# Latent attention in a two-layer decoder trunk: transposed value products for two heads at once, query sums of squares in column groups, key scalings moved between chunks

### Which function is being tuned?

```python
def mla_layer(x, pos, past, norm_g, w_in, q_a_norm, kv_a_norm, w_uq, w_uk, w_uv, q_norm, k_norm, w_out):
    ...
    q = rms_norm((rms_norm(cq, q_a_norm) @ w_uq).reshape(B, T, MLA_HEADS, QK_HEAD), q_norm)
    q_nope, q_rope = q[..., :QK_NOPE], rope(q[..., QK_NOPE:], pos)
    c = rms_norm(ckv, kv_a_norm)
    k_nope = jnp.einsum('btc,chd->bthd', c, w_uk)
    krf = kr.astype(f32)
    ssq = jnp.sum(jnp.square(k_nope.astype(f32)), axis=-1) + jnp.sum(krf * krf, axis=-1)[..., None]
    inv_r = lax.rsqrt(ssq / QK_HEAD + EPS)
    ...
        k = jnp.concatenate([k_nope * k_norm[:QK_NOPE], kr_rot], axis=-1) * inv_r[..., None]
        v = jnp.einsum('btc,chv->bthv', c, w_uv)
        o = causal_block_attention(jnp.concatenate([q_nope, q_rope], axis=-1), k, v)
    ...
    y = o.reshape(B, T, MLA_HEADS * V_HEAD).astype(x.dtype) @ w_out
```

### Which lines change?

- Values: the stationary operand is now the value block (128 keys x 64 channels) and the turned probabilities move, 512, 384, 256 and 128 columns for the four key blocks. Two heads write to the two halves of the PSUM partitions in turn. It runs once in two iterations, for a pair of heads.
- Row sums: in the iterations between, TensorE spreads the reciprocals of both heads' row sums over 64 rows each (eight products with the identity moving), and VectorE multiplies them with a copy of the sums that ScalarE made. The transposes of the pairs are gone.
- Query sums of squares: four tiles' squares are kept, and after tiles 4, 8 and 11 eight products with 32 stationary columns write to four groups of partitions. The sums land in other rows, so the root is taken over 128 rows, the turned roots are 128x128 transposes, and the sample roots are gathered by one product. A new constant table is loaded, and the order of the rotated heads in the weights changes.
- Key scalings: three for each of the tiles 6 to 11, each after one of the tile's first three chunks, in place of three after each tile from tile 5 on.

```diff
-            def query_tile(t):
+            def query_tile(t, keys):
...
                     ins = products(2 * p, whi[e][:, ks], wlo[e][:, ks], cqh[:, k, :], cql[:, k, :], k == 0, k == 3)
+                    if k < 3 and k < len(keys):
+                        key_scale(keys[k])
                 ins.then_inc(gemm_ready[p], 1)
 
-            def query_square(t):
-
-                pe.wait_ge(*((tile_taken[t % 2], tq + t // 2 + 1) if t < 4 else (s('q_sq'), t - 3)))
-                if t == 0:
+            def query_squares(e):
+
+                if e == 0:
+                    for p in range(2):
+                        pe.wait_ge(tile_taken[p], tq + 2)
                     pe.wait_ge(s('ln_ready'), R_KEY + 1)
-                sel = const('sel4')[:, t * 16:(t + 1) * 16] if t < 4 else const('headsel')[:, (t - 4) * 16:(t - 3) * 16]
-                both(4, sel, sq[:, t % 2, :], t == 0, t == 11).then_inc(s('qn_mm'), 1)
+                else:
+                    pe.wait_ge(s('q_sq'), 4 * e)
+                for half in range(2):
+                    for g in range(4):
+                        ins = mm(PS[32 * g:32 * g + 32, 4 + half, 0:HALF], qsel[:, 0, 32 * e:32 * e + 32],
+                                 squares[g][:, half * HALF:(half + 1) * HALF], e == 0, e == 2)
+                ins.then_inc(s('qn_mm'), 1)
...
-            keys = 0
             for t in range(12):
-                query_tile(t)
-                if t >= 1:
-                    query_square(t - 1)
+                query_tile(t, range(MH)[3 * (t - 6):3 * (t - 5)] if t >= 6 else ())
+                if t in (4, 8):
+                    query_squares(t // 4 - 1)
                 if 1 <= t <= 4:
                     query_turn(t - 1)
-                if t >= 5:
-                    for h in range(keys, min(keys + 3, MH)):
-                        key_scale(h)
-                    keys = min(keys + 3, MH)
-            query_square(11)
+            query_squares(2)
             pe.wait_ge(s('rinv_ready'), R_Q + 1)
             pe.wait_ge(s('k_ready'), MH)
+            mm(PS[:, 6, 0:NS], qsel[:, 1, :], rq[:, T:TOK])
             for q in range(4):
-                ins = pe.transpose(PS[:, 7, q * 16:(q + 1) * 16], rq[:, q * 128:(q + 1) * 128], ident[0:16, 0:16])
+                ins = pe.transpose(PS[:, 7, q * 128:(q + 1) * 128], rq[:, q * 128:(q + 1) * 128], ident)
             ins.then_inc(s('sample_mm'), 1)
...
-            def values(h):
-
-                pe.wait_ge(s('pt2_taken'), h + 1)
-                pe.wait_ge(s('otm_ready'), h)
-                if h % 2 == 0:
-                    pe.wait_ge(s('omix_ready'), h // 2)
+            SOURCE = ((0, 0), (1, 0), (2, 0), (1, 384))
+
+            def values(m):
+
+                pe.wait_ge(s('pt2_taken'), 2 * m + 2)
+                pe.wait_ge(s('omix_ready'), m)
+                for kb, (e, at_) in enumerate(SOURCE):
+                    w = (4 - kb) * 128
+                    for o in range(2):
+                        h = 2 * m + o
+                        ins = mm(PS[64 * o:64 * o + 64, 6, kb * 128:512], vtok[:, kb, h * VH:(h + 1) * VH],
+                                 ptsb[:, o, e * 512 + at_:e * 512 + at_ + w], kb == 0, kb == 3)
+                ins.then_inc(s('o_mm'), 1)
+
+            def spread_roots(m):
+
+                pe.wait_ge(s('o_taken'), m + 1)
+                pe.wait_ge(s('rden_ready'), 2 * m + 2)
                 for q in range(4):
-                    for kb in range(q + 1):
-                        e, at_ = TURNED[kb, q]
-                        ins = mm(PS[:, 6, q * VH:(q + 1) * VH], ptsb[:, h % 2, e * 512 + at_:e * 512 + at_ + 128],
-                                 vtok[:, kb, h * VH:(h + 1) * VH], kb == 0, kb == q)
+                    for o in range(2):
+                        ins = mm(PS[64 * o:64 * o + 64, 6, q * 128:(q + 1) * 128],
+                                 rden[:, (2 * m + o) % 4, q:q + 1].broadcast_to([128, 64]), ident)
                 ins.then_inc(s('o_mm'), 1)
 
-            def pair_out(m):
-
-                pe.wait_ge(s('otm_ready'), 2 * m + 2)
-                for q in range(4):
-                    ins = pe.transpose(PS[:, 6, q * 128:(q + 1) * 128], otm[:, q, :], ident)
-                ins.then_inc(s('ott_mm'), 1)
...
-                if i >= 4 and i % 2 == 0:
-                    pair_out(i // 2 - 2)
...
-                if i >= 2:
-                    values(i - 2)
-            pair_out(MH // 2 - 1)
+                if i >= 2 and i % 2 == 0:
+                    values(i // 2 - 1)
+                elif i >= 3:
+                    spread_roots((i - 3) // 2)
...
@@ ScalarE
             def probs_out(h):
 
                 act.wait_ge(s('pt2_mm'), h + 1)
-                act.wait_ge(s('o_mm'), max(h - 1, 0))
+                act.wait_ge(s('o_mm'), max(2 * (h // 2) - 1, 0))
...
             def pair_out(m):
 
-                act.wait_ge(s('ott_mm'), m + 1)
-                act.activation(mix[:, m, 0:T], PS[:, 6, :], ACT.Copy).then_inc(s('omix_ready'), 1)
+                act.wait_ge(s('o_mm'), 2 * m + 1)
+                act.wait_ge(s('omix_ready'), m)
+                act.activation(osum, PS[:, 6, :], ACT.Copy).then_inc(s('o_taken'), 1)
...
                 if 1 <= i <= MH:
                     probs_out(i - 1)
-                if i >= 4 and i % 2 == 0:
-                    pair_out(i // 2 - 2)
+                if i >= 3 and i % 2:
+                    pair_out((i - 3) // 2)
...
-            pair_out(MH // 2 - 1)
             out_high(KD - 1)
...
@@ VectorE
-            def values_out(h):
-
-                dve.wait_ge(s('o_mm'), h + 1)
-                dve.wait_ge(s('ott_mm'), h // 2)
-                st(dve.reciprocal(rden[:, :], den[:, h % 3, :]))
-                st.sync()
-                st(tt(otm[:, :, (h % 2) * VH:(h % 2 + 1) * VH], PS[:, 6, 0:256].rearrange("p (q v) -> p q v", v=VH), over(rden[:, :], VH), ALU.mult),
-                   s('otm_ready'))
+            def roots(h):
+
+                dve.wait_ge(s('p_ready'), h + 1)
+                if h >= 4:
+                    dve.wait_ge(s('o_mm'), 2 * (h // 2 - 1))
+                st(dve.reciprocal(rden[:, h % 4, :], den[:, h % 3, :]), s('rden_ready'))
+
+            def pair_scaled(m):
+
+                dve.wait_ge(s('o_mm'), 2 * m + 2)
+                st(tt(mix[:, m, 0:T], osum, PS[:, 6, :], ALU.mult), s('omix_ready'))
...
-                if i >= 2:
-                    values_out(i - 2)
+                if 1 <= i <= MH:
+                    roots(i - 1)
+                if i >= 3 and i % 2:
+                    pair_scaled((i - 3) // 2)
```

More of the change, by code:

```diff
@@ L252, in build @@
         krraw, krg, krt, krsq = (flat(W_PM + (4 + e) * TOK, TOK, 32) for e in range(4))
-        rq = flat(W_PM + 4 * TOK, TOK, 16)
+        rq = flat(W_PM + 4 * TOK, TOK)
         wkr = flat(W_K + 15 * TOK, KD * RD).rearrange("p (k n) -> p k n", n=RD)
@@ L259, in build @@
         rope = by3(flat((2 * KD + 28) * TOK + WORK - 2 * TOK, 2 * TOK))
-        pm, ptsb, otm = flat(W_PM, 1280), flat(W_PT, 2560).rearrange("p (a n) -> p a n", a=2), flat(W_OT, 512).rearrange("p (a n) -> p a n", a=4)
+        squares = (sq[:, 0, :], sq[:, 1, :], flat(W_PM + 5 * TOK, TOK), flat(W_PM + 6 * TOK, TOK))
+        pm, ptsb, osum = flat(W_PM, 1280), flat(W_PT, 2560).rearrange("p (a n) -> p a n", a=2), flat(W_OT, 512)
         ctxt = flat(W_SM, 256).rearrange("p (k h b) -> p k h b", k=2, b=NS)
@@ L264, in build @@
         qa = nc.alloc_sbuf_tensor_at("qa", [128, 2, NS, 32], F32, offset=outlo1_at)
+        qsel = nc.alloc_sbuf_tensor_at("qsel", [128, 2, 128], F32, offset=outlo1_at + 4 * 768)
         qkn = nc.alloc_sbuf_tensor_at("qkn", [128, 8, 2, NS], F32, offset=outlo1_at + 4 * 640)
@@ L273, in build @@
         rqs, qr, krn = sb("rqs", 128, 4, MH), sb("qr", 128, ROUNDS, 32), sb("krn", 128, ROUNDS)
-        mx, nb, den, rden = sb("mx", 128, 4), sb("nb", 128, 4), sb("den", 128, 3, 4), sb("rden", 128, 4)
+        mx, nb, den, rden = sb("mx", 128, 4), sb("nb", 128, 4), sb("den", 128, 3, 4), sb("rden", 128, 4, 4)
         smx, rqn, invn, nbs, dens, pn, rdens = sb("smx", 128, ROUNDS, 5), *(sb(n, 128, ROUNDS) for n in ("rqn", "invn", "nbs", "dens", "pn", "rdens"))
@@ L307, in build @@
             rest_hi rest_split krot_copied kb_mm k_ready v_mm v_ready q_sq qn_mm q_raw qrot_mm q_turned q_roped
-            s_mm nb_ready p_ready pt2_mm pt2_taken o_mm otm_ready ott_mm omix_ready
+            s_mm nb_ready p_ready pt2_mm pt2_taken o_mm rden_ready o_taken omix_ready
             gk_ready sample_mm snew_ready unit_mm sc_taken smx_ready sp_ready spt_mm spt_taken
@@ L467, in _ @@
             pool.dma_start(rope, A['rope']).then_inc(g_loaded, 16)
+            pool.dma_start(qsel[:, :, :], A['qsel']).then_inc(g_loaded, 16)
             sum_squares(2)
@@ L472, in _ @@
             pool.wait_ge(s('big_stored'), 32)
-            pool.wait_ge(g_loaded, 16 * (len(SMALLS) + 1))
+            pool.wait_ge(g_loaded, 16 * (len(SMALLS) + 2))
```

(62 more changed lines are left out.)

### Where does the old version spend its time?

One profiled execution on the slowest core, in us unless ns is written; L12 is line 12 of the kernel. 1 busy time (PEld: TensorE's weight loads), 2 busy tenths in 40 slices (PEclk: granted clock), 3 DMA queues, 4 the chain that ended last, 5 costly groups with the idle time before them and its releaser, 6 DMA issues.

```text
span 1587.1 us, 29335 instructions
## 1 busy us (share of the span) xinstructions
PE 1519.4 (96%) x11922; PEld 1420.7 (90%) x11922; DVE 755.2 (48%) x1268; ACT 593.4 (37%) x906; POOL 160.3 (10%) x193
## 2 busy tenths in 40 slices
PE   7999988887999999999999999999899999999999
PEld 7999978885779999999999967677799999999998
DVE  7677466664773444443232326455434444443222
ACT  5344432223424434432222364356434443442211
POOL 1000022220620000000010000353020000000000
PEclk9899999999999999999999999899899999999999
DMA  6122200003243332333332420365322233322332
GB/s 217 56 91 79 81 1 1 1 1 124 66 144 106 87 93 93 93 93 96 93 90 83 122 75 33 94 178 156 129 74 82 91 93 93 93 93 86 88 95 77
DMA packets 46592, 140.27 MB, mean 88 GB/s; under 512 B 6768, under 2 KB 16080, under 8 KB 45616
## 3 DMA queue, kind: packets, MB, share of 16 engines
q1 hardware_dynamic: 40128, 114.38, 23.7%
q0 software_dynamic: 6096, 20.60, 4.2%
q10 hardware_dynamic: 288, 4.19, 0.7%
HBM read 130.34 MB, written 7.76 MB: 87 GB/s over the span
## 4 chain that ended last, share of the span: by engine, by line
PE 86%; DVE 6%; ACT 3%; issue 3%; DVEq 0%; DMA 0%; POOL 0%; ACTq 0%; POOLq 0%
PE PS L509 84%; DVE arena L1662 1%; PE PS L994 1%; DVE arena L1730 0%; ACT wsplit L1149 0%; DVE arena L1657 0%; DVE arena L1652 0%; DVE arena L1768 0%; DVE wsplit L1573 0%; DVE arena L1749 0%; DMA gains<-in_gains 0%; ACT arena L1472 0%; ACT rinv L1136 0%; DVE arena L1801 0%; ACT arena L1281 0%
## 5 line engine op out<-in xcount | busy, mean ns | idle before, releaser
L509 PE MATMUL PS<-xnh,wsplit 128*128 128x260 f32 x3904 | 638.1, 285 | 14.2 <-DVE wsplit L1573 11.3
L509 PEld LDWEIGHTS PS<-xnh,wsplit 128*128 128x128 f32 x3904 | 541.5, 190 | 16.2 <-DVE wsplit L1573 11.8
L509 PE MATMUL PS<-xnl,wsplit 128*128 128x260 f32 x1952 | 395.0, 284 | 0.0
L1149 ACT ACTIVATE wsplit<-wring 128x1024 fp32r<-128x1024 f32 x176 | 182.9, 1041 | 450.0 <-PE PS L509 443.1
L1573 DVE TENSOR_TENSOR wsplit<-wring,wsplit 128x1024 fp32r<-128x1024 f32 x176 | 211.0, 1200 | 215.7 <-ACT wsplit L1149 215.7
L509 PEld LDWEIGHTS PS<-xnl,wsplit 128*128 128x128 f32 x1952 | 302.5, 190 | 0.0
L509 PE MATMUL PS<-hidh,wsplit 128*128 128x260 f32 x1408 | 226.6, 283 | 0.0
L509 PE MATMUL PS<-arena 128*128 128x128 f32 (+4 forms) x1328 | 199.6, 316 | 14.5 <-DVE arena L1730 6.6
L509 PEld LDWEIGHTS PS<-arena 128*128 128x128 f32 (+2 forms) x1328 | 166.6, 199 | 45.1 <-issue 25.0
L509 PEld LDWEIGHTS PS<-hidh,wsplit 128*128 128x128 f32 x1408 | 192.9, 188 | 0.0
L509 PE MATMUL PS<-hidl,wsplit 128*128 128x260 f32 x704 | 141.3, 282 | 0.0
(11 more groups left out here) (364 smaller groups left out, 1658.3 us busy)
## 6 DMA issues: line engine op xcount, KB each, us to landing
wring<-in_w_gu SPq DMA_DIRECT2D x88, 512.0 KB, 3.5
wring<-in_w_dn SPq DMA_DIRECT2D x32, 512.0 KB, 3.5
wring<-in_w_proj SPq DMA_DIRECT2D x28, 512.0 KB, 3.6
wring<-in_w_dn SPq DMA_DIRECT2D x16, 384.0 KB, 3.1
wring<-in_w_outa SPq DMA_DIRECT2D x8, 512.0 KB, 3.6
wring<-in_w_inc SPq DMA_DIRECT2D x8, 512.0 KB, 3.5
wring<-in_w_uq SPq DMA_DIRECT2D x8, 512.0 KB, 4.7
wring<-in_w_outc SPq DMA_DIRECT2D x8, 512.0 KB, 4.2
```

The costliest lines, as they stand in the source:

```text
L509: return pe.matmul(out, lhsT, rhs, start=start, stop=stop)
L1149: act.activation(dst[:, 0:w], wring[u][:, 0:w], ACT.Copy).then_inc(s('w_hi'), 1)
```

### How fast was the old version?

| what | value |
|---|---|
| median of 3 runs | 1588.0 us (1587.28 to 1588.25) |
| the profiled execution | 1588.74 us, span 1587.1 us |
| mean granted TensorE clock | 0.974 |
| TensorE matmuls (PE) | 1519.4 us busy, 96% |
| TensorE weight loads (PEld) | 1420.7 us, 90% |
| VectorE (DVE) / ScalarE (ACT) / GpSimd (POOL) | 755.2 / 593.4 / 160.3 us |
| chain of waits | PE 86%, DVE 6%, ACT 3%, issue 3% |

### What happened to the run time?

The edit saved 1.0% of the run time.

The changed kernel takes 1571.35 us against 1588.3 us (medians of six runs each): a ratio of 0.9896, 95% interval 0.987 to 0.9922. The forecast was 1564 us with 1558 to 1573. Some executions of every kernel here, the kernel before included, come out some 4 to 12 us longer at a lower mean granted clock.

What follows compares the result with a forecast made beforehand. TensorE was taken to bound the query stage and attention loop. Savings of 8.7 + 2.6 + 10.5 + 3 = 24.8 us, less about 0.5 us, gave 1563.7, predicted as 1564 us, 8 times in 10 between 1558 and 1573.

Steps and rivals of the forecast that it cites:

- The price of products in column groups: TensorE, both stages: sixteen square products about 1.07 us, a pair's values 2.2 to 2.4, root spreading 0.9 to 1.0.
- The way to slower: Attention: halves do not overlap, a pair takes 4.8 us, spreading 2 us; adds some 27 us, 1591 us; slower 0.04.
- The sum of the squares, 8.7 us: Query stage: square products fall from 11.8 us in twelve groups to 3.1 us in three, saving 8.7 us.
- Spread key scalings hide 2.6 us of waits: Query stage: spreading the scalings hides about 2.6 of the 4.43 us TensorE idles, mostly waits for VectorE.
- Attention, 13.5 us: Attention: 10.5 us remain from eight pairs after waits, and the loop's end gives some 3 us more.
- 16 us gross: Attention: cheaper value products and spreading in place of transposes save about 2.0 us for each of eight pairs.
- the waits: Attention: spreading waits for ScalarE's copies of the probabilities, then the sums, taking back 0.4 to 0.95 us a pair.
- 3 us at the end: End of the attention loop, serial before the change: gives some 3 us more.

Runs made afterwards that it cites:

- attention part alone: Transposed values for pairs, spread roots and multiplication on VectorE, on the query stage of the kernel before: 1578.7 us against 1588.2, ratio 0.9948.
- query part alone: Squares in column groups and spread key scalings, on the attention loop of the kernel before: 1581.09 us against 1588.2, ratio 0.9965.

### Why was the prediction right, and which steps of it missed?

**The cause of the outcome.** The kernel became 1% faster, 1571.35 us for 1588.3, because two sets of small products on TensorE, which bounds both stages, now run next to each other in column groups of the array. With the attention part alone the kernel took 1578.7 us (9.5 less), with the query part alone 1581.09 (7.1 less), and the two add. For the attention an experiment shows that taking turns between the two heads is what counts: with the same instructions, but one head's products behind the other's, the sixteen took 3.85 us a pair instead of 2.30 and the kernel 1583.93 us, 12.6 more, and the attention stretch was then even longer than before the change (148.04 for 144.94 us). For the squares it is read from the traces: twelve groups of four products, 0.98 us each, became three groups of sixteen that take 1.01 us each; no kernel with these sixteen in one column group was run.

**The price of products in column groups: right.** It was read off products of the old kernel with 32 and 64 columns: 2.2 to 2.4 us for a pair's values, 0.9 to 1.0 for the spreading, 1.0 us for sixteen square products. The changed kernel's trace has 2.30, 1.02 and 1.01 us. The Trainium skill, "TensorEngine Tiling (Array Packing)", section Key Properties, says that different tiles of the array can load weights and multiply in parallel; the 1.55 us that a pair loses without taking turns agree. The way to slower that the prediction named, no overlap of the halves on long products (4.8 us a pair), fell with it.

**The sum of the squares, 8.7 us: somewhat too large.** Fewer groups should have given 8.7 us. The query stage became 6.6 us shorter in all; with 0.8 us lost on the key scalings (next step) and 0.4 us on the wider transposes behind the root, the squares gave about 7.8. The last sums must wait for ScalarE's last square in either form: from the end of the last tile to the product behind the root the old kernel took about 3.65 us and the new one 3.66, so nothing was gained there. And 0.89 us of idle time came up ahead of the first group, which needs the fourth tile's square as soon as the fifth tile ends.

**"Spread key scalings hide 2.6 us of waits": wrong in its sign.** The waits for VectorE are indeed gone, but a scaling between two chunks costs 0.59 us, sixteen of them 9.4 us, where five groups of three at 1.64 us and a single one at 0.4 had cost 8.6 us with their waits. So a gain of 2.6 us became a loss of 0.8. The reason is a term that the sum didn't have: the scalings have 64 rows and the chunks 128, and each change between them holds TensorE up. With the scalings' operands filled up with zeros to 128 rows one cost 0.23 us, and the query stage took 50.85 us instead of 56.21. The Trainium skill, "TensorEngine Tiling (Array Packing)", section Key Properties, states that a change of the tiling mode drains TensorE; the 0.35 us that disappear with the 64 rows agree with that. In the new stage spreading still had a use of another kind: with the scalings back in groups from tile 5 on, the stage was 3.25 us longer, as the first group came while VectorE was busy with the rotated heads and waited 2.16 us, and the clock granted to the next tile was 0.63. Of that kernel's eleven executions ten took about 11 us more than the profiled one. Their mean granted clock was 0.970 for 0.977, which by the estimate of span times clock is enough for it; why the clock was lower stays open.

**Attention, 13.5 us: 10.1 us measured, and divided otherwise.** The sum was 16 us gross, 2.0 us for each of eight pairs, less the waits, plus 3 us at the end. The seven pairs inside the loop should so have given 9.2 us, and the loop up to the last transposes of probabilities became only 4.85 us shorter (117.91 for 122.76). The term that was mis-sized is the gross one: TensorE's busy time there fell by 10.35 us, 1.5 a pair and not 2.0. The forecast took 2.42 us for a head's old products and 0.60 us for a pair's old transposes, but these busy times overlap the next group; from start to start they were 2.25 to 2.29 and 0.53 us. By these starts a pair saves 1.75 us; where the rest of the difference went, the runs don't separate. The waits came out inside their range of 0.4 to 0.95 us a pair: idle time in the loop grew by 5.5 us, 0.8 a pair. Of the 7.4 us of it now, 5.5 are waits for two copies on ScalarE: 4.45 for the sums ahead of the spreading, which was foreseen, and 1.04 for the probabilities that were turned in the same iteration, which was not. That second wait isn't all new, as the old loop waited 0.53 us for the same copy in some iterations. With the copy of the sums put first the waits at the spreading were gone, but of 2.7 us taken away in ten iterations 1.0 came back, mostly as a wait for VectorE's sums of the sample contexts.

The end behind the loop, with the last pair, gained 5.25 us (16.93 for 22.18), where 4.3 were forecast. The granted clock has a part in this that the forecast didn't have: the last 32 sample products, unchanged, took 4.64 us at a clock of 0.78 instead of 6.98 at 0.50, while the transposes ahead of them took 2.28 us at 0.53 instead of 1.31 at 1.00. Lines before, then after:

```profile
1130.98 1.31 PE L994 MATMUL PS<-cst,arena 128*128 128x128 f32 x10 [0.18 <-ACT arena L1472]
...
1145.13 6.98 PE L509 MATMUL PS<-arena 128*128 128x16 f32 x32 [0.98 <-DVE arena L2129]
```

```profile
1119.63 2.28 PE L1001 MATMUL PS<-cst,arena 128*128 128x128 f32 x10 [0.94 <-ACT arena L1486]
...
1130.87 4.64 PE L512 MATMUL PS<-arena 128*128 128x16 f32 x32 [0.98 <-DVE arena L2150]
```

The time lay inside the range and near its upper end: the mechanism of the column groups was right, and 16.95 us came of the 24.3 forecast. The query stage (10.8 us net forecast, 6.6 measured) and the pairs in the loop (9.2 forecast, 4.85 measured) were both too favourable. Only the end came out better than forecast, in part by a clock that nobody had counted on, and that much is luck.

### What carries over to other kernels?

Products of 64 or 32 columns are worth issuing in turns to different column groups; the order of the same instructions decided between 2.30 and 3.85 us here, and a trace with such products gave their price in advance. Take the price of what is removed from start to start: busy times that overlap the next group made a saving of 1.5 us a pair look like 2.0. Before small products are strewn between large ones, count the changes of shape: operands with fewer rows than their neighbours paid 0.35 us for each insertion here, and zeros in the unused rows removed that. When a bounding engine is made faster, look for who must now deliver within the same iteration: here the waits, most of them for two copies on ScalarE, took back 5.5 of the 10.35 us of busy time that the loop saved.

### What did the runs show of the hardware?

- A 64-row product of 512 columns between 128-row products costs 0.59 us, the same one with 128 rows 0.23 us.
- Sixteen products with 32 columns in four column groups take 1.01 us, four with 16 columns in one group 0.98 us; each moves 260 columns.
- Two heads' products of 128 x 64 that follow each other without taking turns take 3.85 us, less than twice the 2.30 us of the same products in turns; why, these runs don't show.
- The granted clock fell to half and came back later, at other times in other executions. In the changed kernel TensorE waited 1.72 us for the root at the end of the query stage, ran at 1.00 to about 1007 us, then at 0.50 (1.2 GHz) to about 1014 us. With ScalarE's copy of the sums put first, an execution of 1580.52 us, the clock fell within the same wait, at about 1002.7 us, and stayed at 0.50 to about 1019.9 us, although TensorE was busy without a break from 1004.68 us on; it was at 0.50 again from about 1023.3 to 1033.5 us, where the changed kernel had a second stretch from 1017.4 to 1020.8 us. These are 27 us at half clock for 10. As an estimate, half of the difference, some 8.6 us, is the most that was lost by it, of the 12 us by which this execution is longer than the median of the kernel's other four.
